# Attention values with v stationary and y produced transposed, on 8 cores

### What is the reference?

```python
def hybrid_layer(x, ...):
    proj = rms_norm(x, norm_attn_g) @ w_in          # 1024 -> q, k, v of two groups
    ...
    ya = global_gqa_attention(qa, ka, va)           # 8 heads of 64, 2 key/value heads, 512 keys
    yb = neighbourhood_attention(qb, kb, vb, ...)   # 8 heads of 64, window in the 2-D grid
    y = jnp.concatenate([rms_norm(ya, out_norm_a_g), rms_norm(yb, out_norm_b_g)], axis=-1)
    x = x + y @ w_out
    u = rms_norm(x, norm_mlp_g) @ w_up
    u = jnp.square(jax.nn.relu(u))
    return x + u @ w_down                           # and a last rms_norm
```

### What does the change do?

v becomes the stationary operand (64 columns) and the turned probabilities the moving one (128 columns). Of each pair of heads, one result goes to PSUM partitions 0 to 63 and the other to 64 to 127, and the two alternate, so y comes out transposed. `turn_y` goes. Queries are now columns, so the softmax division needs the inverse sums along the other axis: VectorE widens them (`widen_inverses`), TensorE turns them (`scale_rows`), ScalarE copies them (`keep_scale`), VectorE multiplies (`scale_y`). The mean square of y is now a sum across partitions: a square on ScalarE, `sum_squares` on VectorE, and a one-column product with ones (`mean_square`). ScalarE takes the root for group B later in its list. The rows of w_out and the gains of group A are reordered ahead of the launch to fit the pairs.

```diff
-YT_BANKS = ((6, 6), (6, 7))
+SCALE_BANKS, Y_STAT_BANKS = (7, 6), T_BANKS
...
+def paired_heads(rows):
+
+    half = rows[:AH * HD].reshape(KVH, AH // KVH, HD, *rows.shape[1:]).swapaxes(0, 1)
+    return np.concatenate([half.reshape(AH * HD, *rows.shape[1:]), rows[AH * HD:]])
...
+                for t in range(2):
+                    for half in range(2):
+                        h = 2 * p + half
+                        mm = nc.tensor.matmul(ps[Y_BANKS[GRP_B]][head_rows(half), tok(p)], vb[:, t, h * HD:(h + 1) * HD],
+                                              turned[:, p % T_SLOTS, tok(2 * half + t)], start=(t == 0), stop=(t == 1))
+                mm.then_inc(values_done, 1)
+
+            def values_a(j):
+
+                if j == 0:
+                    pe.wait_ge(scale_kept, GRP_B + 1)
                 for half in range(2):
-                    h = 2 * p + half
-                    for t in range(2):
-                        mm = nc.tensor.matmul(ps[Y_BANKS[GRP_B]][:, h * HD:(h + 1) * HD],
-                                              turned[:, p % T_SLOTS, tok(2 * half + t)],
-                                              vb[:, t, h * HD:(h + 1) * HD], start=(t == 0), stop=(t == 1))
-                mm.then_inc(values_done, 1)
-
-            def values_a(j):
-
-                for half in range(2):
-                    b = BH // 2 + 2 * j + half
-                    wait_turned_sb(pe, b)
-                    h = half * (AH // KVH) + j
-                    for t in range(TILES):
+                    wait_turned_sb(pe, BH // 2 + 2 * j + half)
+                for t in range(TILES):
+                    for half in range(2):
+                        b = BH // 2 + 2 * j + half
                         v0 = t * KV + (KVH + half) * HD
-                        mm = nc.tensor.matmul(ps[Y_BANKS[GRP_A]][:, h * HD:(h + 1) * HD],
-                                              turned[:, b % T_SLOTS, tok(t)], pj_kv[:, v0:v0 + HD], start=(t == 0),
-                                              stop=(t == TILES - 1))
-                    mm.then_inc(values_done, 1)
+                        mm = nc.tensor.matmul(ps[Y_BANKS[GRP_A]][head_rows(half), tok(j)], pj_kv[:, v0:v0 + HD],
+                                              turned[:, b % T_SLOTS, tok(t)], start=(t == 0), stop=(t == TILES - 1))
+                        if t == TILES - 1:
+                            mm.then_inc(values_done, 1)
+
+            def scale_rows(g):
+
+                pe.wait_ge(linv_wide_ready, g + 1)
+                if g == GRP_A:
+                    pe.wait_ge(y_written, GRP_B + 1)
+                for i in range(4):
+                    mm = nc.tensor.matmul(ps[SCALE_BANKS[g]][:, tok(i)],
+                                          square[:, g, tok(i)], ident[:, :], start=True, stop=True)
+                mm.then_inc(scales_done, 1)
+
+            def mean_square(g):
+
+                pe.wait_ge(y_sum_ready, g + 1)
+                nc.tensor.matmul(ps[Y_STAT_BANKS[g]][:, 0:1], y_sum[:, g, :], ones[:, 0:1], start=True,
+                                 stop=True).then_inc(y_ms_ready, 1)
...
             values_b(2)
+            scale_rows(GRP_B)
             values_b(3)
...
-            def turn_y(g):
-                pe.wait_ge(y_written, g + 1)
-                for j in range(4):
-                    k = yT_block(g, j)
-                    mm = nc.tensor.transpose(turned_block(YT_BANKS[g], j), y[:, k * P:(k + 1) * P], ident[:, :])
-                mm.then_inc(y_turned, 1)
-
...
-            turn_y(GRP_B)
             turn_probs(10)
             turn_probs(11)
+            scale_rows(GRP_A)
             values_a(2)
             values_a(3)
             out_b(0)
+            mean_square(GRP_B)
             out_b(1)
-            turn_y(GRP_A)
             out_b(2)
             out_b(3)
+            mean_square(GRP_A)
...
+            def keep_scale(g):
+                act.wait_ge(scales_done, g + 1)
+                nc.scalar.copy(square[:, 2 + g, :], ps[SCALE_BANKS[g]][:, :]).then_inc(scale_kept, 1)
+
             def square_y(g):
                 act.wait_ge(y_written, g + 1)
-                nc.scalar.activation(square[:, g, :], y[:, half_cols(1 - g)], ACT.Square,
-                                     accum_out=y_ms[:, g:g + 1]).then_inc(y_ms_ready, 1)
+                act.wait_ge(y_written, g + 1)
+                nc.scalar.activation(square[:, g, :], y[:, half_cols(1 - g)], ACT.Square).then_inc(y_sq_ready, 1)
 
             def root_y(g):
 
                 act.wait_ge(y_ms_ready, g + 1)
-                nc.scalar.activation(y_rms[:, g:g + 1], y_ms[:, g:g + 1], ACT.Sqrt, bias=eps[:, 0:1],
+                nc.scalar.activation(y_rms[:, g:g + 1], ps[Y_STAT_BANKS[g]][:, 0:1], ACT.Sqrt, bias=eps[:, 0:1],
                                      scale=1.0 / BANK).then_inc(y_rms_ready, 1)
 
             def yT_high(g):
-                act.wait_ge(y_turned, g + 1)
+                act.wait_ge(y_written, g + 1)
                 for j in range(4):
                     k = yT_block(g, j)
-                    nc.scalar.mul(yT_hi[:, k, :], turned_block(YT_BANKS[g], j),
+                    nc.scalar.mul(yT_hi[:, k, :], y[:, k * P:(k + 1) * P],
                                   gains[:, 0, k:k + 1]).then_inc(yT_hi_ready, 1)
...
             splits(OUT + 2, OUT + 4)
+            keep_scale(GRP_B)
             exponent(12)
...
             yT_high(GRP_B)
             keep_turned(10)
+            keep_scale(GRP_A)
+            splits(OUT + 5, OUT + 8)
+            yT_high(GRP_A)
+            square_y(GRP_A)
             root_y(GRP_B)
-            splits(OUT + 5, OUT + 8)
-            square_y(GRP_A)
+            splits(UP[0], UP[0] + 2)
             root_y(GRP_A)
-            yT_high(GRP_A)
-            splits(UP[0], UP[0] + 4)
+            splits(UP[0] + 2, UP[0] + 4)
...
-            def head_out(g):
+            def invert_sums(g):
 
                 units = slice(g * BH, (g + 1) * BH)
+                dve.wait_ge(probs_ready, BH * (g + 1))
                 nc.vector.reciprocal(linv[:, units], lsum[:, units]).then_inc(linv_ready, 1)
+
+            def widen_inverses(g):
+
+                dve.wait_ge(linv_ready, g + 1)
+                nc.vector.tensor_copy(square[:, g, :].rearrange("p (h d) -> p h d", d=HD),
+                                      over(linv[:, g * BH:(g + 1) * BH], 2, HD)).then_inc(linv_wide_ready, 1)
+
+            def scale_y(g):
+
                 dve.wait_ge(values_done, (BH // 2, BLOCKS)[g])
-                dve.wait_ge(linv_ready, g + 1)
-                src = ps[Y_BANKS[g]][:, :].rearrange("p (h d) -> p h d", d=HD)
-                dst = y[:, half_cols(1 - g)].rearrange("p (h d) -> p h d", d=HD)
-                if g == GRP_A:
-                    src = src.rearrange("p (f j) d -> p f j d", f=KVH)
-                    dst = dst.rearrange("p (f j) d -> p f j d", f=KVH)
-                    scale = over(linv[:, units].rearrange("p (j f) -> p f j", f=KVH), 3, HD)
-                else:
-                    scale = over(linv[:, units], 2, HD)
-                nc.vector.tensor_tensor(dst, src, scale, ALU.mult).then_inc(y_written, 1)
+                dve.wait_ge(scale_kept, g + 1)
+                nc.vector.tensor_tensor(y[:, half_cols(1 - g)], ps[Y_BANKS[g]][:, :], square[:, 2 + g, :],
+                                        ALU.mult).then_inc(y_written, 1)
+
+            def sum_squares(g):
+
+                dve.wait_ge(y_sq_ready, g + 1)
+                nc.vector.reduce_sum(y_sum[:, g, :], square[:, g, :].rearrange("p (j q) -> p q j", q=P), AX_X).then_inc(
+                    y_sum_ready, 1)
 
             def yT_low(g):
                 for j in range(4):
                     k = yT_block(g, j)
 
-                    dve.wait_ge(yT_hi_ready, 4 * g + last_of_bank(YT_BANKS[g], j) + 1)
-                    nc.vector.scalar_tensor_tensor(yT_lo[:, k, :], turned_block(YT_BANKS[g], j),
-                                                   gains[:, 0, k:k + 1], yT_hi[:, k, :].bitcast(F32), ALU.mult,
-                                                   ALU.subtract).then_inc(yT_lo_ready, 1)
+                    dve.wait_ge(yT_hi_ready, 4 * g + j + 1)
+                    nc.vector.scalar_tensor_tensor(yT_lo[:, k, :], y[:, k * P:(k + 1) * P], gains[:, 0, k:k + 1],
+                                                   yT_hi[:, k, :].bitcast(F32), ALU.mult, ALU.subtract).then_inc(
+                                                       yT_lo_ready, 1)
...
+            invert_sums(GRP_B)
             split(OUT + 1)
+            widen_inverses(GRP_B)
             keep_turned(5)
             splits(OUT + 2, OUT + 4)
             row_maxes(6)
             keep_turned(7)
-            head_out(GRP_B)
+            scale_y(GRP_B)
             row_maxes(7)
             keep_turned(9)
+            invert_sums(GRP_A)
+            widen_inverses(GRP_A)
             split(OUT + 4)
             dve.wait_ge(tables_landed, 16)
             keep_turned(11)
```

(20 more changed lines are left out.)

### What does the profiler show before the change?

How to read it: one execution, slowest core, us unless ns; L and a number is a source line. 1 busy time by engine, 2 the same in 40 slices (tenths; PEclk the granted TensorE clock), 3 DMA queues, 4 the chain that set the end, 5 groups by cost and what they waited for, 6 DMA issues and landing times.

```text
span 194.5 us, 2737 instructions; the slowest of 8 cores (193.1 to 194.5 us)
## 1 busy us (share of the span) xinstructions
PE 181.9 (94%) x980; PEld 150.7 (78%) x980; DVE 152.8 (79%) x208; ACT 146.6 (75%) x231; POOL 12.3 (6%) x13
## 2 busy tenths in 40 slices
PE   7679689999999999999999999999999999999980
PEld 7679358778868788988687888888888888888880
DVE  0469694699793989718999999999969999599521
ACT  3778564987829896989369999998789777996112
POOL 0000001400000000067000000000000000000130
PEclk9999999999999999999999999999999999999997
DMA  5999999999999999307999999999999999991003
GB/s 134 265 314 251 324 333 282 339 284 312 332 342 301 297 305 410 143 0 175 309 270 336 340 292 334 321 349 329 295 322 322 372 319 320 325 350 53 0 3 108
DMA packets 16158, 52.56 MB, mean 270 GB/s; under 512 B 1680, under 2 KB 2064, under 8 KB 16144
## 3 DMA queue, kind: packets, MB, share of 16 engines
q1 hardware_dynamic: 16144, 52.38, 84.7%
HBM read 51.85 MB, written 0.52 MB: 269 GB/s over the span
## 4 chain that ended last, share of the span: by engine, by line
PE 69%; DVE 9%; DMA 8%; ACT 7%; issue 3%; SPq 2%; ACTq 0%; DVEq 0%
PE ps L536 18%; PE ps L538 17%; PE ps L537 17%; DMA w_raw<-w_in 8%; DVE w_lo L1064 5%; PE ps L576 5%; PE ps L662 3%; PE ps L580 3%; ACT w_hi L855 2%; SPq L491 2%; PE ps L792 2%; PE ps L637 2%; DVE x_sq L1074 1%; ACT probs L933 1%; PE ps L605 1%
## 5 line engine op out<-in xcount | busy, mean ns | idle before, releaser
L1064 DVE TENSOR_TENSOR w_lo<-w_raw,w_hi 128x1024 fp32r<-128x1024 f32 (+1 forms) x63 | 70.1, 1145 | 7.5 <-ACT w_hi L855 6.8
L855 ACT CAST w_hi<-w_raw 128x1024 fp32r<-128x1024 f32 (+1 forms) x66 | 62.2, 980 | 9.3 <-DMA w_raw<-w_in 5.6
L1064 DVE TENSOR_TENSOR late_lo<-late_raw,w_hi 128x1024 fp32r<-128x1024 f32 x24 | 28.0, 1222 | 4.3 <-ACT w_hi L855 4.2
L536 PE MATMUL ps<-w_hi,uT_hi 128*128 128x512 f32 (+1 forms) x72 | 26.7, 371 | 0.0
L538 PE MATMUL ps<-w_hi,uT_lo 128*128 128x512 f32 (+1 forms) x72 | 26.4, 367 | 0.0
L855 ACT CAST w_hi<-late_raw 128x1024 fp32r<-128x1024 f32 x24 | 24.2, 1056 | 2.4 <-PE ps L538 2.4
L536 PE MATMUL ps<-w_hi,x1T_hi 128*128 128x512 f32 x64 | 25.4, 397 | 0.0
L538 PE MATMUL ps<-w_hi,x1T_lo 128*128 128x512 f32 x64 | 25.0, 390 | 0.0
L537 PE MATMUL ps<-w_lo,x1T_hi 128*128 128x512 f32 x42 | 16.4, 390 | 0.0
L537 PE MATMUL ps<-late_lo,uT_hi 128*128 128x512 f32 (+1 forms) x44 | 15.9, 362 | 0.0
L538 PEld LDWEIGHTS ps<-w_hi,uT_lo 128*128 128x128 f32 x72 | 13.5, 188 | 2.4
(11 more groups left out here) (147 smaller groups left out, 334.0 us busy)
## 6 DMA issues: line engine op xcount, KB each, us to landing
w_raw<-w_up SPq DMA_DIRECT2D x21, 512.0 KB, 16.2
late_raw<-w_down SPq DMA_DIRECT2D x19, 512.0 KB, 14.7
w_raw<-w_in SPq DMA_DIRECT2D x16, 512.0 KB, 16.9
w_raw<-w_down SPq DMA_DIRECT2D x13, 512.0 KB, 17.5
w_raw<-w_out SPq DMA_DIRECT2D x8, 512.0 KB, 17.8
w_raw<-xkv SPq DMA_DIRECT2D x8, 384.5 KB, 9.6
early_raw<-w_up SPq DMA_DIRECT2D x6, 512.0 KB, 12.8
late_raw<-w_up SPq DMA_DIRECT2D x5, 512.0 KB, 10.7
```

The costliest lines, as they stand in the source:

```text
L536: nc.tensor.matmul(out, a_hi, b_hi, start=first, stop=False, skip_group_check=shared)
L855: nc.scalar.copy(hi(n), raw(n)).then_inc(hi_split, 1)
L1064: nc.vector.tensor_tensor(lo(n), raw(n), hi(n).bitcast(F32), ALU.subtract).then_inc(lo_dve, 1)
```

### How long did it take before?

| what | value |
|---|---|
| median of 3 runs | 196.05 us |
| profiled execution, its own time | 196.24 us |
| its span on the slowest core | 194.5 us (cores 193.1 to 194.5) |
| PE busy | 181.9 us (94%) |
| DVE busy | 152.8 us (79%) |
| ACT busy | 146.6 us (75%) |
| chain that ended last | PE 69%, DVE 9%, DMA 8%, ACT 7%, issue 3% |

### What was expected?

Attention was taken as bound in turn by PE and its ACT and DVE feeders, then by PE; values ending 0.6 us earlier, little of it kept, made about 0.4 us less: 195.7 us, range 194.8 to 197.1.

### What happened to the run time?

The kernel now needs 2.0% more time.

The changed kernel takes 200.07 us, the median of 4 runs (199.58 to 201.32); the kernel before took 196.29 us beside it (4 runs). The ratio, estimated from the single runs, is 1.0204, with a 95% interval of 1.0153 to 1.0255: slower, by some 1.5 to 2.6%.

The account below looks back on a forecast made before the run.

Parts of the forecast that it names:

- Value products in the two column halves of the array run at once: Last two value products of group A on PE: 32 instructions take about 1.8 us instead of 3.68, 1.8 less.
- PE ends the value products 0.6 us earlier: Attention on PE: faster values and dropped y turns, less scale turns, mean-square products and a wait, end values 0.6 us earlier.
- ScalarE's 1.28 us table load moves to just ahead of its first split of the up weights: ScalarE's list: the load moves from 81.51, behind the last turned block, to ahead of the split beginning at 88.51.
- VectorE's first split of the up weights, behind the y of group A, starts within 0.2 us of 89.60 us: VectorE's split that x1 waits behind: its start stays within 0.2 us of 89.60, perhaps running shorter as GpSimd finishes earlier.
- The product for the mean square of y at about 0.2 us: Added work on PE: two mean-square products, about 0.2 us each.
- The other side: Value products on PE: column halves run one after the other, 0.11 us per instruction, ending at 197.0 us; slower's chance 0.29.

### Why was the prediction wrong?

The prediction was 195.7 us, no change that counts, at most 197.1 us; the kernel took 200.07 us, 2.0% more than before. The main cause is that VectorE's four operations for the low part of group A's y (`yT_lo`) now read two tensors in SBUF while GpSimd's splits do the same: they take 5.46 us instead of 1.13 us. With the y of group A kept in PSUM, GpSimd's work left as it is and the operations started 1.3 us later, behind ScalarE's square of y, they took 1.12 us, and the kernel 194.78 us, 0.9963 of the kernel before.

- **Value products in the two column halves of the array run at once: right.** The last two value products of group A passed in 1.90 us where they had taken 3.49 us, from first start to the next instruction's start, with the same 32 instructions and twice the moving columns. About 1.8 us was forecast. The Trainium skill's page "TensorEngine Tiling (Array Packing)" (Key Properties) says that different tiles can load weights and multiply in parallel; the trace agrees: the products of the two halves start 0.01 us apart and the next pair 0.11 us behind, which makes 0.06 us per instruction against 0.11 before.
- **PE ends the value products 0.6 us earlier: the direction was right, the size half of that.** From the end of the last exponent's read to the first output product it is 3.73 us on the slowest core, where it was 4.04 us: 0.3 us earlier. The eight turns of group A's inverse sums took 1.08 us instead of the estimated 0.9, and the values 1.90 us instead of 1.8; together that is about the missing 0.3 us.
- **ScalarE's 1.28 us table load moves to just ahead of its first split of the up weights: right.** It runs at 87.35 us and that split begins at 88.80 us, at about the place forecast (88.51 us in the kernel before).
- **VectorE's first split of the up weights, behind the y of group A, starts within 0.2 us of 89.60 us: this step failed.** The forecast leaves room only for a `yT_lo` of about its duration from before, 1.13 us, though the change moves its source from PSUM to SBUF. GpSimd was counted only as ending earlier, not as running beside it. In the trace, two of the four operations ended 0.16 and 0.15 us after a GpSimd split that had begun before them. The sum of squares behind them ended at 92.38 us, and VectorE's first up split began at 92.31. The Trainium skill's page "SBUF — State Buffer" (Who interferes with whom) says that a VectorE instruction with two SBUF inputs contends with a GpSimd instruction that reads SBUF, and its "Summary: rules for kernel authors" that the second one to issue blocks until the first finishes; the trace agrees, with 2.49 us for an operation that takes 0.34 us alone. With GpSimd's three splits moved to VectorE the four took 1.13 us again, y still in SBUF, and the kernel took 194.79 us (0.9958).
- **The product for the mean square of y at about 0.2 us: wrong by its wait.** It stands in PE's list ahead of products that don't need it, so PE waited 2.44 us for the sum. With that one product moved behind half of the output product, and `yT_lo` as slow as before the move (5.51 us), the kernel took 195.98 us (1.0022). In that order the lateness costs about 0.6% against the two kernels without it (0.9958 and 0.9963); in the order of the changed kernel, with its wait and the clock behind it, it costs about 2.4% against the same two.
- **TensorE's clock was not in the sum.** After the 2.44 us wait, the granted clock of five of the eight cores fell to 1.2 GHz. On the slowest core the next nine output products took 3.62 us, where nine at 0.23 us make 2.1. With the wait filled by ten products that nobody reads, the clock stayed at 2.4 GHz on all cores and the kernel took 197.50 us (1.0109): roughly half of the whole loss was clock.
- **The other side was sought in the wrong place.** The way to a slower kernel that the prediction named, column halves one after the other at 197.0 us, didn't come about.

What the turned value products are worth by themselves is shown in part only. With GpSimd's splits in place on both sides, the changed kernel with the y of group A in PSUM measured 0.9963 of the kernel before (0.9947 to 0.9979), a small gain; how much of it is the 0.31 us wait of PE at the turn of x1, which the kernel before has and this one hasn't, was not separated. With those splits moved to VectorE on both sides, the changed kernel measured 0.9958 (0.9940 to 0.9976) and the kernel before 0.9968 (0.9955 to 0.9982) of the kernel before as it was; the intervals overlap.

### What carries over to other kernels?

When a change moves an operand of VectorE from PSUM to SBUF, see what GpSimd does at that time: a duration from before holds only if the place of the operands and the neighbour stay the same. An operation that waits for another engine belongs behind the independent work in an in-order list. And a wait of TensorE may have to be priced twice, once as idle time and once for the clock behind it.

### What did the hardware show?

- In the changed kernel VectorE and GpSimd took turns by whole instructions, and VectorE paid for nearly all of it: GpSimd's splits took 2.40, 2.45 and 2.44 us (7.20 us together, against 7.14 us in the kernel before), while two VectorE operations took 2.49 and 2.47 us instead of 0.34. An operation with the same output from one PSUM and one SBUF tensor took its usual time beside GpSimd (four in 1.12 us).
- Behind the same idle time of TensorE, 2.44 to 2.47 us, the clock fell on five cores and not on three of the same execution; with the wait filled it fell on none. With 1.28 us (the mean-square product moved), no core's clock fell between 84 and 100 us.
